# First step of three feed-forwards computed tile by tile, with the first tile's transposes ahead of the last quarter of the product before the norm

## The diff under test

- In feed-forwards 1 to 3 the first step is computed with x stationary and the weights moving, tile 0 first (high, then low part of x), then tile 1's transposes, then tile 1: 48 matmuls for each tile, g and u together. The result has tokens on partitions, so h of that step is transposed (four transposes) after the next step's g product.
- The weights of that step are split inside the ring (two slots for each unit, held until the step's product is done), before the norm; for f = 2 within the last steps of f = 1. The splits of the second step's weights stand behind the norm's copies.
- Tile 0's transposes of norms 3, 4 and 6 stand in TensorE's program ahead of the last quarter of the product; the eight warm-up matmul calls between the tiles are gone there. VectorE makes tile 0's low part before the last residual.
- Two semaphores are merged into one to make room for a new one.

```diff
+TILE_NORMS = (3, 4, 6)
...
 def add_ffn(f):
+                if f > 0 and kind < 2 and s_ == 0:
+                    units.append((k, src, (f_mm[kind], NSTEP * f + 1)))
+                    units.append((0, None, (f_mm[kind], NSTEP * f + 1)))
+                else:
+                    units.append((k, src, (f_lo[kind], NSTEP * f + s_ + 1)))
...
 def norm_dve(dve, own, L, alpha):
             residual(1, 0)
+            if L in TILE_NORMS:
+                low_part(0, 0)
+                low_part(0, 1)
             residual(1, 1)
...
+        def norm_pe(pe, L, tiles=range(TT), warm=None):
+            for t in [tiles] if isinstance(tiles, int) else tiles:
+                keep_warm(pe, WARM[t] if warm is None else warm)
...
         def place_of(f, kind, s_):
+            if f > 0 and kind < 2 and s_ == 0:
+                n = at_unit["f", f, kind, 0]
+                return ring_r[:, (n + 1) % RING, :], ring_r[:, n % RING, :]
...
 def ffn_act(act, f):          # ffn_dve in the same way
-            split_act(act, f, 1, 0)
+            if f == 0:
+                split_act(act, f, 1, 0)
+            else:
+                split_act(act, f, 0, 1)
+                split_act(act, f, 1, 1)
...
+                if by_tile:
+                    act.wait_ge(f_turn, f)
+                    nc.scalar.activation(h_hi[:, 0], h_turned, ACT.Copy).then_inc(f_hhi, 1)
+                    split_act(act, f, 2, 0)
...
+                if f == 1 and s_ == NSTEP - 2:
+                    split_act(act, 2, 0, 0)
+                    split_act(act, 2, 1, 0)
...
+        h_turned = bank[4][:].rearrange("p (m t) -> p m t", m=2)
+
+        def norm_and_ffn_pe(pe, f, L):
+            n_split = SPLIT_NORMS.index(L)
+
+            def first_of_tile(t, part):
+                x = xp_[part]
+                for k in range(KT):
+                    if k % 4 == 0:
+                        if part == 0:
+                            pe.wait_ge(G["ln_evac"], 4 * L + 2 * t + k // 4 + 1)
+                        else:
+                            pe.wait_ge(G["ln_lo"], 4 * n_split + 2 * t + k // 4 + 1)
+                    for kind in range(2):
+                        for n, w in enumerate(place_of(f, kind, 0)[0:2 - part]):
+                            i = nc.tensor.matmul(bank[kind][:, t * FSTEP:(t + 1) * FSTEP], x[:, k, t * P:(t + 1) * P],
+                                                 w[:, k * FSTEP:(k + 1) * FSTEP],
+                                                 start=(t == 0 and part == 0 and k == 0 and n == 0),
+                                                 stop=(part == 1 and k == KT - 1), skip_group_check=True)
+                        if part == 1 and t == 1 and k == KT - 1:
+                            i.then_inc(f_mm[kind], 1)
+
+            pe.wait_ge(f_lo[0], NSTEP * f + 1)
+            pe.wait_ge(f_lo[1], NSTEP * f + 1)
+            first_of_tile(0, 0)
+            first_of_tile(0, 1)
+            norm_pe(pe, L, 1, 0)
+            first_of_tile(1, 0)
+            first_of_tile(1, 1)
+            ffn_pe(pe, f, L)
...
 def down_last():
                     for hf in range(2):
+                        if t == 1 and hf == 1 and NORM_AFTER[f] in TILE_NORMS:
+                            norm_pe(pe, NORM_AFTER[f], 0, 0)
...
 def ffn_pe(pe, f, L):
             for s_ in (1, 2):
                 up(0, s_, base + s_)
+                if f > 0 and s_ == 1:
+                    pe.wait_ge(f_h, base + 1)
+                    for m in range(2):
+                        for t in range(TT):
+                            i = nc.tensor.transpose(h_turned[:, m, t * P:(t + 1) * P], h_raw[:, t, m * P:(m + 1) * P], ident[:])
+                    i.then_inc(f_turn, 1)
                 up(1, s_, base + s_)
...
 def ml_pe(pe):
             project(1, 0, (6, 7))
+            norm_pe(pe, 3, 0, 0)
             project(1, 1, range(KT))
...
 def at_pe(pe):
             project(1, 0, (KT - 1,))
+            norm_pe(pe, 6, 0, 0)
             project(1, 1, range(KT))
...
 @block.tensor
-            norm_pe(pe, 3)
-            ffn_pe(pe, 1, 3)
-            norm_pe(pe, 4)
-            ffn_pe(pe, 2, 4)
+            norm_and_ffn_pe(pe, 1, 3)
+            norm_and_ffn_pe(pe, 2, 4)
             norm_pe(pe, 5)
             at_pe(pe)
-            norm_pe(pe, 6)
-            ffn_pe(pe, 3, 6)
+            norm_and_ffn_pe(pe, 3, 6)
...
 @block.vector                 # @block.scalar in the same way
             ffn_first_dve(dve, 1)
+            split_dve(dve, 1, 1, 0)
             norm_dve(dve, own, 3, ALPHA_2)
             ffn_dve(dve, 1)
-            ffn_first_dve(dve, 2)
             norm_dve(dve, own, 4, ALPHA_2)
...
             ffn_first_dve(dve, 3)
+            split_dve(dve, 3, 1, 0)
             norm_dve(dve, own, 6, ALPHA_2)
             ffn_dve(dve, 3)
```

More of the change, by code:

```diff
@@ L144, in build @@
         landed = [sem(f"landed{i}") for i in range(RING)]
+        s_side = sem("s_side")
         s_x, s_misc, s_gbrow, s_out = sem("s_x"), sem("s_misc"), sem("s_gbrow"), sem("s_out")
@@ L215, in build @@
         spare = nc.alloc_sbuf_tensor_at("spare", [P, 4, UNIT], F32, offset=parts_at - KT * T * 4)
-        s_spare = sem("s_spare")
         def spare_view(j, half):
@@ L267, in sync_program @@
                             sp.dma_start(wri[k0 - row:k1 - row, gate, :, col:col + j1 - j0],
-                                          blocks[m, k0 - m * BW:k1 - m * BW, :, j0 - m * BW:j1 - m * BW]).then_inc(s_wri, 16)
+                                          blocks[m, k0 - m * BW:k1 - m * BW, :, j0 - m * BW:j1 - m * BW]).then_inc(s_side, 16)
                 if n >= RING:
@@ L318, in sync_program @@
                 for j, w in enumerate((w1, w3)):
-                    sp.dma_start(spare_view(j, half), w[2, :, 4 * half:4 * half + 4, :]).then_inc(s_spare, 16)
+                    sp.dma_start(spare_view(j, half), w[2, :, 4 * half:4 * half + 4, :]).then_inc(s_side, 16)
             for e in (3, 4):
@@ L364, in build @@
         f_silu, f_h, f_hhi, f_hlo = sem("ffn_silu"), sem("ffn_h"), sem("ffn_hhi"), sem("ffn_hlo")
+        f_turn = sem("ffn_turn")
         ml = {n: sem("ml_" + n) for n in ("xT", "gp", "af", "l", "logf", "cum", "diag", "q", "k", "v", "o", "qs", "ks", "vs",
@@ L393, in add_ffn @@
                     src, k = out2[f][:, 2 * s_:2 * s_ + 2, :], 2
-                units.append((k, src, (f_lo[kind], NSTEP * f + s_ + 1)))
+                if f > 0 and kind < 2 and s_ == 0:
[3 more added lines that the diff above has]
+                    units.append((k, src, (f_lo[kind], NSTEP * f + s_ + 1)))
         def add_split(key, k, src, used):
@@ L539, in residual, with low_part @@
                 own.did(nc.vector.bn_stats(stats[:, t, hf, :], v))
+            def low_part(t, b):
+                dve.wait_ge(G["ln_evac"], 4 * L + 2 * t + b + 1)
+                nc.vector.tensor_tensor(x_lo[:, 4 * b:4 * b + 4, t * P:(t + 1) * P], turned(t, b),
+                                        x_hi[:, 4 * b:4 * b + 4, t * P:(t + 1) * P].bitcast(F32), ALU.subtract) \
+                    .then_inc(G["ln_lo"], 1)
             def moments(t):
@@ L574, in norm_dve @@
             if L in SPLIT_NORMS:
[L575 to L580, removed]
+                for t, b in ((1, 0), (1, 1)) if L in TILE_NORMS else ((0, 0), (1, 0), (0, 1), (1, 1)):
+                    low_part(t, b)
         def turned(t, b):
@@ L608, in keep_warm @@
                 nc.tensor.matmul(bank[7][:, 0:P], ident[:], ident[:], start=True, stop=True)
-        def norm_pe(pe, L):
-            for t in range(TT):
-                keep_warm(pe, WARM[t])
+        def norm_pe(pe, L, tiles=range(TT), warm=None):
+            for t in [tiles] if isinstance(tiles, int) else tiles:
+                keep_warm(pe, WARM[t] if warm is None else warm)
                 for k in range(KT):
@@ L624, in build @@
         wri = x_parts[:, 0:4 * GATE_COLS].rearrange("p (g q j) -> p g q j", g=2, q=2)
-        s_wri, s_wzero = sem("s_wri"), sem("s_wzero")
+        s_wzero = sem("s_wzero")
         s_par, s_parT, s_xT0, s_xT0b = sem("s_par"), sem("s_parT"), sem("s_xT0"), sem("s_xT0b")
@@ L672, in gates_of @@
                 if q == 0:
-                    pe.wait_ge(s_wri, 16 * GATE_PIECES)
+                    pe.wait_ge(s_side, 16 * GATE_PIECES)
                     pe.wait_ge(s_parT, 2)
@@ L899, in early_hidden @@
                         if e == 2 and k == 0 and j == 0:
-                            pe.wait_ge(s_spare, 64)
+                            pe.wait_ge(s_side, 16 * GATE_PIECES + 64)
                         w = unit_view(n, 4) if e < 2 else spare_view(j, k // 4)
@@ L1235, in place_of @@
         def place_of(f, kind, s_):
-            return slots(f)[0 if kind == 2 and s_ == NSTEP - 1 else kind]
+            if f > 0 and kind < 2 and s_ == 0:
+                n = at_unit["f", f, kind, 0]
+                return ring_r[:, (n + 1) % RING, :], ring_r[:, n % RING, :]
```

(67 more changed lines are left out.)

## The computation

```python
def layer_norm_2(x, g, b):
    xf = x.astype(jnp.float32)
    mu = jnp.mean(xf, axis=-1, keepdims=True)
    var = jnp.mean(jnp.square(xf - mu), axis=-1, keepdims=True)
    return ((xf - mu) * lax.rsqrt(var + LN_EPS) * g + b).astype(x.dtype)

def swiglu(x, w_in, w_out):
    gu = x @ w_in
    g, u = gu[..., :D_FF], gu[..., D_FF:]      # D_FF = 2816
    return (jax.nn.silu(g) * u) @ w_out

    for l in range(DEPTH_2):
        x = layer_norm_2(ALPHA_2 * x + 0.5 * swiglu(x, ffn_w_in[l, 0], ffn_w_out[l, 0]), ln_g[l, 0], ln_b[l, 0])
        ...   # y = mlstm_mixer (l = 0) or window_attention (l = 1)
        x = layer_norm_2(ALPHA_2 * x + y, ln_g[l, 1], ln_b[l, 1])
        x = layer_norm_2(ALPHA_2 * x + 0.5 * swiglu(x, ffn_w_in[l, 1], ffn_w_out[l, 1]), ln_g[l, 2], ln_b[l, 2])
```

## Where the time went without the edit

| what | before |
|---|---|
| median of three runs | 1694.98 us (1694.79 to 1697.49) |
| the profiled execution | 1697.26 us, span 1695.5 us |
| TensorE matmul (PE) busy | 1592.3 us, 94% |
| TensorE weight load (PEld) busy | 1172.1 us, 69% |
| VectorE (DVE) busy | 779.7 us, 46% |
| ScalarE (ACT) busy | 505.8 us, 30% |
| GpSimd (POOL) busy | 61.4 us, 4% |
| mean granted TensorE clock | 0.976 of full |

### Profiler output for the unedited kernel

One profiled execution on the slowest core, in us unless ns is written; L12 is line 12 of the kernel. 1 busy time (PEld: TensorE's weight loads), 2 busy tenths in 40 slices (PEclk: granted clock), 3 DMA queues, 4 the chain that ended last, 5 costly groups with the idle time before them and its releaser, 6 DMA issues.

```text
span 1695.5 us, 21971 instructions
## 1 busy us (share of the span) xinstructions
PE 1592.3 (94%) x9238; PEld 1172.1 (69%) x9238; DVE 779.7 (46%) x1028; ACT 505.8 (30%) x573; POOL 61.4 (4%) x104
## 2 busy tenths in 40 slices
PE   8997899999999998999998899999999997899997
PEld 7744433333333336999896689998999986689997
DVE  1584411111111116544656675456544566564445
ACT  1251100000000003334354234342443435433432
POOL 2000000000000000000000000000000000000000
PEclk9997899999999999999999999999999998999999
DMA  6705799999999999753223578554554221387500
GB/s 198 250 1 232 290 415 429 428 429 429 428 428 429 429 412 353 268 183 114 75 78 122 174 243 292 185 185 161 202 190 157 98 76 74 100 288 264 193 0 26
DMA packets 149457, 395.27 MB, mean 233 GB/s; under 512 B 9442, under 2 KB 109920, under 8 KB 136592
## 3 DMA queue, kind: packets, MB, share of 16 engines
q1 hardware_dynamic: 146656, 385.67, 60.5%
q0 software_dynamic: 2736, 8.68, 1.4%
HBM read 393.28 MB, written 1.05 MB: 233 GB/s over the span
## 4 chain that ended last, share of the span: by engine, by line
PE 67%; DMA 14%; DVE 10%; issue 3%; SPq 3%; ACT 2%; POOL 1%; POOLq 0%; DVEq 0%; ACTq 0%
PE bank L1355 29%; DMA ring<-in_moe_w_dram 14%; PE bank L1368 12%; PE bank L885 8%; PE bank L914 2%; PE bank L697 2%; SPq L267 2%; PE bank L1343 2%; PE bank L1575 1%; PE bank L902 1%; PE bank L644 1%; PE bank L1900 1%; PE bank L934 1%; DVE stats L539 1%; PE bank L683 1%
## 5 line engine op out<-in xcount | busy, mean ns | idle before, releaser
L885 PE MATMUL bank<-ring,arena 128*64 128x512 f32 x928 | 228.4, 596 | 9.5 <-DMA ring<-in_moe_w_dram 9.5
L1355 PE MATMUL bank<-x_hi,split_u_hi 128*128 128x256 f32 x688 | 194.9, 283 | 0.0
L1355 PE MATMUL bank<-x_hi,split_u_lo 128*128 128x256 f32 x688 | 194.7, 283 | 0.0
L1355 PE MATMUL bank<-x_lo,split_u_hi 128*128 128x256 f32 x688 | 194.7, 283 | 0.0
L1355 PE MATMUL bank<-x_lo,split_g_hi 128*128 128x256 f32 x656 | 185.6, 283 | 0.0
L1355 PE MATMUL bank<-x_hi,split_g_lo 128*128 128x256 f32 x656 | 185.6, 283 | 0.0
L1355 PE MATMUL bank<-x_hi,split_g_hi 128*128 128x256 f32 x656 | 185.6, 283 | 0.0
L885 PEld LDWEIGHTS bank<-ring,arena 128*64 128x64 f32 x928 | 69.3, 137 | 146.3 <-issue 114.7
L1265 DVE TENSOR_TENSOR split_g_lo<-ring,split_g_hi 128x2048 fp32r<-128x2048 f32 x47 | 107.7, 2292 | 127.7 <-ACT split_g_hi L1259 127.7
L1115 DVE SCALAR_TENSOR_TENSOR arena<-arena,work 128x256 f32<-128x256 f32 x32 | 15.5, 485 | 287.7 <-PE bank L934 287.7
L1265 DVE TENSOR_TENSOR split_u_lo<-ring,split_u_hi 128x2048 fp32r<-128x2048 f32 x45 | 103.1, 2292 | 69.0 <-ACT split_u_hi L1259 69.0
(11 more groups left out here) (352 smaller groups left out, 2504.8 us busy)
## 6 DMA issues: line engine op xcount, KB each, us to landing
ring<-in_moe_w_dram SPq DMA_DIRECT2D x92, 2048.0 KB, 19.1
ring<-in_ffn_w_in_dram SPq DMA_DIRECT2D x88, 1024.0 KB, 5.5
ring<-in_ffn_w_out_dram SPq DMA_DIRECT2D x44, 1024.0 KB, 5.5
ring<-in_ml_w_in_dram SPq DMA_DIRECT2D x12, 1024.0 KB, 5.2
ring<-in_rec_w_in_dram SPq DMA_DIRECT2D x10, 1024.0 KB, 11.6
ring<-in_at_w_in_dram SPq DMA_DIRECT2D x6, 1024.0 KB, 5.2
ring<-in_rec_w_out_dram SPq DMA_DIRECT2D x5, 1024.0 KB, 13.6
gb_row<-in_ln_g_dram POOLq DMA_DIRECT2D x8, 512.0 KB, 7.3
```

Source lines behind the costliest of these rows:

```text
L885: i = nc.tensor.matmul(bank[4 + p][64 * j:64 * j + 64, :], xe[p][:, k, :], unit_view(n, 4)[:, k % 4, :], start=(k == 0), stop=(k == KT - 1))
L1355: i = nc.tensor.matmul(up_bank(kind, s_)[:, m * T:(m + 1) * T], w, xp_[b][:, k, :], start=(k == 0 and j == 0), stop=(k == KT - 1 and j == 2))
```

## On the chip

The kernel needs nearly the same time, 0.25% more.

| | before | after |
|---|---|---|
| median | 1694.98 us (1693.14 to 1697.49, 11 runs) | 1699.59 us (1698.05 to 1701.29, 11 runs) |
| ratio to before | | 1.0025, 95% interval 1.0017 to 1.0033 |
| span of the profiled execution | 1695.5 us | 1697.9 us |
| PE busy | 1592.3 us | 1590.9 us |
| mean granted TensorE clock | 0.976 | 0.972 |

The account below looks back on a forecast made before the run. TensorE was taken to bound the feed-forwards except around each norm. Norm 3's loss, norm 4's gain and about zero at norm 6 gave -0.7 us, plus 2.3 us for the clock: 1696.5 us, range 1690.5 to 1701.5.

Parts of the forecast that it names:

- within 0.2%: Whole kernel: time within 0.2% of the kernel before, chance 0.5, against faster 0.2 and slower 0.3.
- the hole behind the norm: Before the first step at norm 3: TensorE idles 6.0 us for VectorE's tile 1 chain; the change fills it.
- norm 3: First step ends at 1006.1 instead of 1005.4, h's transposes cost some 0.6: about 1.3 us lost without the clock.
- wait for tile 0: Norm 3, ahead of the last quarter: TensorE waits about 4.3 us until VectorE has finished tile 0's halves.
- four transposes of h: First step at norm 3: four extra transposes of h cost some 0.6 us.
- the second weight split: VectorE splits the second weight unit before the norm: 1.7 us later at norm 3, 1.0 at norm 6.
- Norm 4's gain: Before norm 4: quarter of 2.7 us, splits in the step loop, wait of 1.7 us; some 2 us gained.
- The clock at the held quarters: New TensorE idle stretches of 4 to 5 us may halve the clock: 2.3 us added for two such places.
- Norm 6: Third quarter ends near 1485.6, tile 0 ready at 1490.0 and 1490.7: about zero change without the clock.
- The strongest way to slower: Both waits leave the whole 5.47 us quarter at half clock, 5.5 us lost at each: about 1705 us.

## Review

### Why the prediction was right on the whole, and which terms were too small

The forecast was 1696.5 us in a range of 1690.5 to 1701.5, with "within 0.2%" as the likeliest case; measured were 1699.59 us, slower by 0.25%. The time lies in the range, and the reason for the missing gain was the one given: the tile-by-tile step fills the hole behind the norm, but the transposes moved ahead of the last quarter open another in front of it. The rise was forecast at 1.6 us and measured at 4.6. One clock term was too small and one was absent, which is why the likeliest of the three cases was not the one that came.

The main cause: the change puts tile 0's eight transposes on TensorE ahead of the last quarter of the product, where tile 0 is not ready. TensorE then stands idle for VectorE (4.24 us at norm 3, 1.33 at norm 4, 4.94 at norm 6) with a quarter behind that could have run. Put back behind the quarter, with the tile-by-tile step kept (VectorE's two low parts of tile 0 moved back with them), the kernel took 1685.73 us: 13.9 us less than with the change and 9.1 less than before. With that placement alone added to the kernel before, it took 1713.1 us, 18.3 more. So the change joins a gain of 9 us to a loss of 14. With warm-up matmuls in the waits of norms 3 and 6, which held the clock at full, it took 1696.06 us: of the 13.9 us the clock behind these waits was about 3.5, and the rest came from where the transposes stand.

The quarter did not pass the transposes: in the chain of waits at norm 3 its matmuls begin at 986.75, where the transposes end. It was ready before: with the transposes put back behind it, the last 60 matmuls of the product ran in one piece. The Trainium skill states such an order in "TensorE: Matmul & The Clock Gate", section "Step-by-step: what each phase is for": weight loads may be pulled ahead, matmuls stay in program order. The 986.75 above agrees with it.

By stretches, cut at the same places in both profiles (the forecast with half of its 2.3 us for the clock at each of norms 3 and 6):

| stretch | forecast, us | measured, us |
|---|---|---|
| norm 3 | +2.45 | +3.44 |
| norm 4 | -2 | -2.19 |
| norm 5 and attention | 0 | +1.92 |
| norm 6 | +1.15 | +1.14 |

Point by point, first norm 3 with its terms (without the clock in the forecast):

| term | forecast, us | measured, us |
|---|---|---|
| wait for tile 0 | 4.3 | 4.24 |
| tile 0's transposes, ahead of the quarter | 1.2 | 1.97 |
| last quarter | 5.47 | 6.95 |
| first half of the step | 5.74 | 5.76 |
| tile 1's transposes and copy | 1.1 | 1.12 |
| second half | 5.74 | 6.02 |
| four transposes of h | 0.6 | 0.44 |

- **The wait for tile 0** was sized from VectorE's rows and held. The part of it that was laid to the second weight split (1.7 us at norm 3, 1.0 at norm 6) held as well: with that split moved behind tile 0's norm the waits were 2.72 and 4.08 us, shorter by 1.52 and 0.86.
- **Norm 4's gain** of some 2 us was right: 2.19. Its quarter is only half as long, and its splits went into the step loop.
- **The clock at the held quarters** was counted with 2.3 us for two places; that was the mis-sized term, at norm 3 above all. At norm 3 it cost 0.65 on the transposes (1.97 against 1.32 with warm-up matmuls in front) and 1.48 on the quarter (6.95 against 5.47), at norm 6 0.65 and 0.46 (5.93 against 5.47): 3.2 us together. Less its 2.13 us, norm 3 lost 1.31, and 1.3 was forecast without the clock. With warm-up matmuls in both waits both quarters took 5.47 us and the kernel 1696.06, 3.5 us less.
- **Norm 6** came out as forecast (+1.14 against +1.15), and the clock as good as cancels in it. The forecast of about zero without the clock comes out only with the first 48 products at full clock; they took 6.82 us before, at a granted clock of 0.81, and 5.75 after. The 1.07 us given back there are close to the 1.11 that the clock cost at the held quarter.
- **Norm 5** was not in the forecast at all: its code is unchanged, yet norm 5 and the attention took 1.92 us longer, 1.49 of it in the 48 products behind the norm (7.23 us against 5.74), at a granted clock of 0.79 over 8 us. With 14 warm-up calls there instead of 8 those took 5.74 us again and the stretch was shorter by 2.8 us, in a single profile. So these 1.49 us were the clock; where the other 0.43 went is open. The forecast had asked only what TensorE does where the change acts.
- **The strongest way to slower**, both held quarters entirely at half clock for about 1705 us, did not happen: the quarters took 6.95 and 5.93 us, not 10.9.

What stays open is why the clock fell behind norm 5 in the change and not before, as TensorE did the same ahead of it. It fell in all four profiles that have the tile-by-tile step and norm 5's own eight calls (7.23, 7.23, 6.71 and 6.63 us), and not in the two without the step (5.74 twice); one profile of each is too few to say that the step decides it. That the kernel after loses clock as a whole is no accident of one profile: its eleven executions had a mean granted clock of 0.970 to 0.972, nineteen of the kernel before 0.975 to 0.979. Such a mean does not say at which norm.

### What to carry to other kernels

An instruction moved earlier in an engine's program also holds up all that stands behind it there: before moving it, compare the time at which its input is ready with the time at which the engine reaches it. Work that is ready belongs ahead of work that waits; here the last quarter ahead of the first tile's transposes is worth 13.9 us, the clock included, and what fills the hole then comes after both. A change that joins two moves should be priced as two, since the sum of +0.25% hid a gain of 9 us.

### What the runs showed of the hardware that was not expected

Idle stretches of the same length left the clock full in one kernel and halved it in another. TensorE's timeline at norm 5, in the kernel before:

```profile
1380.77 0.66 PE L616 MATMUL bank<-ident,x_tok 128*128 128x128 f32 x4 [1.61 <-DVE x_tok L555]
1382.22 0.66 PE L616 MATMUL bank<-ident,x_tok 128*128 128x128 f32 x4 [0.79 <-DVE x_tok L555]
```

and in the kernel after:

```profile
1380.06 0.66 PE L627 MATMUL bank<-ident,x_tok 128*128 128x128 f32 x4 [1.61 <-DVE x_tok L567]
1381.51 0.66 PE L627 MATMUL bank<-ident,x_tok 128*128 128x128 f32 x4 [0.79 <-DVE x_tok L567]
```

Both stood 1.61 and 0.79 us, and the 48 products behind took 5.74 us before and 7.23 after. The window there in the kernel after (granted clock third from the right):

```profile
1382.00:1390.00 8.00, 8.00 (x57) 8.00 (x56) 6.34 (x6) 5.15 (x6) 0.85 (x2) 0.79 0.39 133
```

0.79 is a mean over the two levels, 1.2 and 2.4 GHz. One and the same held quarter at norm 6, in two kernels that differ only in warm-up calls at norm 5, took 5.93 and 7.27 us. Executions of one and the same kernel differ too: the four with the transposes put back took 1686.53 and 1687.51 us at a mean granted clock of 0.973, 1684.93 and 1684.13 us at 0.976 and 0.977. So the price of a hole in clock is better given as a spread than as a number: in these two pairs of profiles 1.3 and 1.5 us. The Trainium skill, "TensorE: Matmul & The Clock Gate", section "What's actually happening", says that the moment of the change depends on a phase that does not start anew with the kernel and varies from run to run. These times and rows agree with the variation; no run here shows such a phase.
